# Taking the softmax sum from the value product of a causal attention kernel

## What was changed

The value product is turned round. Before, Vp is stationary and up to 512 columns of exponentials move; after, each 128x128 block of exponentials is stationary and 129 columns move: the 128 latent values and a column of ones, so that column 128 of the result is the softmax sum with the queries on the partitions. A head has two accumulators of one bank each (`oa` for query blocks 0 and 1, `ob` for 2 and 3). At the end of a half VectorE takes the reciprocal of the two sums and scales the two blocks; four transposes and a copy bring the head back to the layout that w_uv needs. The running sums, their ones product and the logarithm and exponential of ScalarE are gone. The planner has new constants and limits, and so gives another order to all engines.

```diff
+def columns_in(m, kb, half):
+
+    return max(0, 2 * half + 2 - max(2 * half, c0_of(m, kb) // 128))
+
+
+def last_with(m, h, half):
+
+    return tile_no(m, h, 16 * m + (8 * half + 7))
...
 PE, ACT, DVE, POOL = range(4)
-PACE = {PE: 1.003, ACT: 0.92, DVE: 0.917, POOL: 1.019}
+PACE = {PE: 0.9659, ACT: 0.92467, DVE: 0.91411, POOL: 1.0938}
...
-        "oe": [{ACT: 0.6, DVE: 0.69}, {PE: 1.1}, {ACT: 0.6, PE: 0.22}, {ACT: 0.64}, {DVE: 0.45}, {DVE: 0.69}],
+        "oe": [{DVE: 0.55}, {DVE: 0.55}, {PE: 0.3}, {DVE: 0.42}, {PE: 0.25}, {DVE: 0.69}],
...
+    if kind == "v":
+        return {PE: 0.057 * columns_in(m, block_of(m, it), st)}
...
-        return {"S": (0, 1, 2), "OT": (3, 4), "ez": (8, 9, 10)}.get(use[0], self.common)
+        return {"S": (0, 1, 2), "oa": (3,), "ob": (4,), "ez": (8, 9, 10)}.get(use[0], self.common)
...
-            after((("v", window_of(was), was), 0), (("r", window_of(was), was - was % 2), 0))
+            after((("v", window_of(was), was), 1))
...
-    elif kind == "r":
-        after((("k", m, b) if block_of(m, b) >= 16 * m else ("e", m, b + 1), 0))
-        h = head_of(m, b)
-        if block_of(m, b) == 0:
-            after((("oe", m, h - 2), RS) if h >= 2 else (("oe", m - 1, h + 2), RS))
-    elif kind == "oe" and st == 0:
-        after((("v", m, tile_no(m, b, key_blocks(m) - 1)), 0), (("r", m, tile_no(m, b, key_blocks(m) - 2)), 0))
-    elif kind == "oe" and st == 4 and b == 0:
+    elif kind == "oe" and st < 2:
+        after((("v", m, last_with(m, b, st)), st))
...
-RS = 1
-REST = {"xs": 0, "uk": -0.54314, "trq": 0.119491, "kvw": 1.73, "cn": 0, "cv": 0, "q": 0, "za": 0, "xkl": 0,
-        "kvs": 1.22, "trk": 1, "kv": 0.3, "end": 0.24607, "s": 0.3, "e": 0.3, "k": 0, "r": 0.3, "v": 0.3,
-        "epw": 0, "wc": 1.29695, "out": 0}
-LAG = 0.320508
+REST = {"xs": 0.098185, "uk": 0.3, "trq": 1, "kvw": 2, "cn": 1, "cv": 0, "q": -0.032591, "za": -0.03915,
+        "xkl": 3, "kvs": 1, "trk": 1, "kv": 0.031289, "end": 0.24607, "s": 0.31087, "e": 0.24418,
+        "k": -0.075139, "v": 0, "epw": 3, "wc": 0.84772, "out": 0}
+LIVE = {"cv": (13, 5), "q": (1, 1), "za": (1, 4), "kv": (3, 3), "wc": (9, 3), "out": (5, 2)}
+LAG = 0.32051
...
-    ones_f = A("ones_f", [128, 128], F32)
...
-    Vp = A("Vp", [128, 64, 128], BF16)
+    Vp = A("Vp", [128, 64, VW], BF16)
...
-    racc = [A("racc%d" % i, [128, 2, 512], F32) for i in range(2)]
+    On = [A("On%d" % i, [128, 4, 128], BF16) for i in range(2)]
+    rsum = [A("rsum%d" % i, [128, 4], F32) for i in range(2)]
...
                 h, kb = head_of(a, b), block_of(a, b)
-                c0 = c0_of(a, kb)
+                use = ("oa", "ob")[st]
                 if kb == 0:
-                    evacuated(pe, "OT", a, h)
-                if kb >= 16 * a:
-                    pe.wait_ge(*on("pm", a, b - b % 2))
-                else:
-                    pe.wait_ge(*on("pt", a, b))
-                pe.matmul(bank("OT", a, h)[:, c0:512], lhsT=Vp[:, kb, :], rhs=pt[:, b % NPT, c0:512], start=kb == 0,
-                          stop=kb == key_blocks(a) - 1).then_inc(*sig("pv", a, b))
-            elif kind == "oe" and st == 1:
-                evacuated(pe, "rs", a, b)
-                pe.wait_ge(*on("rtot", a, b))
-                pe.matmul(bank("rs", a, b)[:, :], lhsT=ones_f[:], rhs=racc[b % 2][:, 0, :], start=True,
-                          stop=True).then_inc(*sig("rs", a, b))
+                    evacuated(pe, use, a, h)
+                if st == 0:
+                    if kb >= 16 * a:
+                        pe.wait_ge(*on("pm", a, b - b % 2))
+                    else:
+                        pe.wait_ge(*on("pt", a, b))
+                ins = None
+                for q in range(max(2 * st, c0_of(a, kb) // 128), 2 * st + 2):
+                    ins = pe.matmul(bank(use, a, h)[:, 256 * (q % 2):256 * (q % 2) + 129],
+                                    lhsT=pt[:, b % NPT, 128 * q:128 * q + 128], rhs=Vp[:, kb, 0:129],
+                                    start=kb == 0 and q % 2 == 0, stop=b == last_with(a, h, st))
+                if b == last_with(a, h, st) and st == 0:
+                    ins.then_inc(*sig("oa_v", a, h))
+                elif st == 1:
+                    ins.then_inc(*sig("pv", a, b))
             elif kind == "oe" and st == 2:
+                evacuated(pe, "tro", a, b)
+                pe.wait_ge(*on("ob_n", a, b))
+                for q in range(4):
+                    ins = pe.transpose(out=bankb("tro", a, b)[:, q, :], in_=On[b % 2][:, q, :], identity=idb[:])
+                ins.then_inc(*sig("tro", a, b))
+            elif kind == "oe" and st == 4:
                 evacuated(pe, "uv", a, b)
                 pe.wait_ge(*on("OTb", a, b))
...
-                    act.wait_ge(*on("racc", ma, was - was % 2))
...
-            elif kind == "oe" and st == 0:
-                act.wait_ge(*on("pv", a, tile_no(a, b, key_blocks(a) - 1)))
-                if a or b >= 2:
-                    act.wait_ge(*on("uv", *((a, b - 2) if b >= 2 else (a - 1, b + 2))))
-                act.copy(out=OTb[b % 2][:], in_=bank("OT", a, b)[:, :]).then_inc(*sig("OTb", a, b))
-            elif kind == "oe" and st == 2:
-                act.wait_ge(*on("rs", a, b))
-                if b:
-                    act.wait_ge(*on("o1", a, b - 1))
-                elif a:
-                    act.wait_ge(*on("yaT", a - 1, 3))
-                act.activation(out=ry[:], in_=bank("rs", a, b)[:, :], func=AF.Ln, scale=1.0,
-                               bias=0.0).then_inc(*sig("lnr", a, b))
-            elif kind == "oe" and st == 3:
-                act.wait_ge(*on("lnr", a, b))
-                act.activation(out=ry[:], in_=ry[:], func=AF.Exp, scale=-1.0, bias=0.0).then_inc(
-                    *sig("rinv", a, b))
...
-                    tt(Vp[:, 4 * a:4 * a + 4, :], cst[gp][:, :, 0:128], bc(rcx[:], 2, 128), ALU.mult).then_inc(
+                    dve.memset(Vp[:, 4 * a:4 * a + 4, 128:VW], 1.0)
+                    tt(Vp[:, 4 * a:4 * a + 4, 0:128], cst[gp][:, :, 0:128], bc(rcx[:], 2, 128), ALU.mult).then_inc(
...
-            elif kind == "r":
-                h, kb = head_of(a, b), block_of(a, b)
-                c0 = c0_of(a, kb)
-                sums, two = racc[h % 2], pt[:, b % NPT:b % NPT + 2, c0:512]
-                if kb >= 16 * a:
-                    dve.wait_ge(*on("pm", a, b))
+            elif kind == "oe" and st < 2:
+                use, half = ("oa", "ob")[st], slice(2 * st, 2 * st + 2)
+                sums = rsum[b % 2][:, half]
+                o4 = bank(use, a, b)[:, :].rearrange("p (a b) -> p a b", a=2)
+                if st == 0:
+                    dve.wait_ge(*on("oa_v", a, b))
+                    if a or b >= 2:
+                        dve.wait_ge(*on("tro", *((a, b - 2) if b >= 2 else (a - 1, b + 2))))
                 else:
-                    dve.wait_ge(*on("pt", a, b + 1))
-                if kb == 0:
-                    if a or h >= 2:
-                        dve.wait_ge(*on("rs", *((a, h - 2) if h >= 2 else (a - 1, h + 2))))
-                    dve.tensor_copy(out=sums[:], in_=two).then_inc(*sig("racc", a, b))
-                else:
-                    dve.wait_ge(*on("racc", a, b - 2))
-                    tt(sums[:, :, c0:512], sums[:, :, c0:512], two, ALU.add).then_inc(*sig("racc", a, b))
-            elif kind == "oe" and st == 0:
-                dve.wait_ge(*on("racc", a, tile_no(a, b, key_blocks(a) - 2)))
-                tt(racc[b % 2][:, 0, :], racc[b % 2][:, 0, :], racc[b % 2][:, 1, :], ALU.add).then_inc(
-                    *sig("rtot", a, b))
-            elif kind == "oe" and st == 4:
+                    dve.wait_ge(*on("pv", a, last_with(a, b, 1)))
+                dve.reciprocal(out=sums, in_=o4[:, :, 128]).then_inc(*sig(use + "_r", a, b))
+                dve.wait_ge(*on(use + "_r", a, b))
+                tt(On[b % 2][:, half, :], o4[:, :, 0:128], bc(sums, 2, 128), ALU.mult).then_inc(
+                    *sig(use + "_n", a, b))
+            elif kind == "oe" and st == 3:
+                dve.wait_ge(*on("tro", a, b))
+                if a or b >= 2:
+                    dve.wait_ge(*on("uv", *((a, b - 2) if b >= 2 else (a - 1, b + 2))))
+                dve.tensor_copy(out=OTb[b % 2][:].rearrange("p (a b) -> p a b", a=4),
+                                in_=bankb("tro", a, b)[:, 0:4, :]).then_inc(*sig("OTb", a, b))
+            elif kind == "oe" and st == 5:
                 dve.wait_ge(*on("uv", a, b))
-                dve.wait_ge(*on("rinv", a, b))
-                tt(yo[:, b, :], bank("uv", a, b)[:, :], ry[:], ALU.mult).then_inc(*sig("o1", a, b))
-            elif kind == "oe" and st == 5:
-                dve.wait_ge(*on("o1", a, b))
-                tt(yo[:, b, :], yo[:, b, :], sza[:, a, b, :], ALU.mult).then_inc(*sig("yo", a, b))
+                tt(yo[:, b, :], bank("uv", a, b)[:, :], sza[:, a, b, :], ALU.mult).then_inc(*sig("yo", a, b))
```

(72 more changed lines are left out.)

## The computation

```python
q = (rms_norm(c_q, g_cq) @ w_uq).reshape(B, S, 4, 192)
kv = (rms_norm(c_kv, g_ckv) @ w_ukv).reshape(B, S, 4, 128 + 128)
k = concat([kv[..., :128], broadcast(k_pe)]);  v = kv[..., 128:]
q, k = rope(rms_norm(q, g_q)), rope(rms_norm(k, g_k))
s = einsum('bqhd,bkhd->bhqk', qb, k) / sqrt(192)         # causal mask
o_attn = einsum('bhqk,bkhd->bqhd', softmax(s), v)
y_attn = rms_norm(o_attn * silu(z_a), g_oa)
y_conv = rms_norm(cb * conv3(cc * cx) * silu(z_c), g_oc)
x = x + concat([y_attn, y_conv]) @ w_o
out = x + sigmoid(rms_norm(x, g_pl) @ w_plg) * (p @ w_pl)
```

## Where the time went without the edit

| | us |
|---|---|
| time, median of 3 runs (lowest to highest) | 957.66 (957.01 to 958.74) |
| span of the profiled execution, slowest core (all cores) | 954.3 (950.7 to 954.3) |
| TensorE matmul busy | 839.3 (88%) |
| VectorE busy | 765.6 (80%) |
| ScalarE busy | 719.8 (75%) |
| GpSimd busy | 253.7 (27%) |
| one float32 ones product L1036 in the chain that ended last | 0.86 |
| weight load of 128x128, L1031, mean | 0.098 |
| copy of a head's latent output on ScalarE, L1280, median of 16 | 0.592 |
| share of the chain that ended last: TensorE / ScalarE / VectorE / issue | 61% / 12% / 10% / 11% |

### Profiler output for the unedited kernel

The page is one execution under the profiler, slowest core; times in us unless marked ns, Lnnn a source line. Parts: engine busy times, 40 slices in busy tenths (PEclk is TensorE's granted clock), DMA queues, the critical chain, the costliest instruction groups (busy, mean ns, idle before and its releaser), DMA issues.

```text
span 954.3 us, 20438 instructions; the slowest of 8 cores (950.7 to 954.3 us)
## 1 busy us (share of the span) xinstructions
PE 839.3 (88%) x5145; PEld 456.8 (48%) x5228; DVE 765.6 (80%) x986; ACT 719.8 (75%) x1380; POOL 253.7 (27%) x283
## 2 busy tenths in 40 slices
PE   1769998998967887799988999999899999999986
PEld 1335665553555653655544455444444444444433
DVE  2856795848776998999898989998898776867886
ACT  3464769656756868799998989999896786877746
POOL 3000000000074782654553263530404001100300
PEclk9889999998998999899999999999999999999999
DMA  9982030034083431222250000008300024052112
GB/s 214 187 175 77 1 91 1 2 67 67 1 134 61 73 60 31 46 46 46 46 133 2 1 2 1 2 1 146 65 1 1 2 79 111 23 166 89 56 45 89
DMA packets 16526, 58.27 MB, mean 61 GB/s; under 512 B 2464, under 2 KB 2592, under 8 KB 13472
## 3 DMA queue, kind: packets, MB, share of 16 engines
q0 software_dynamic: 5328, 29.13, 18.5%
q1 hardware_dynamic: 11088, 27.83, 9.3%
HBM read 77.70 MB, written 8.39 MB: 90 GB/s over the span
## 4 chain that ended last, share of the span: by engine, by line
PE 61%; ACT 12%; issue 11%; DVE 10%; POOL 3%; DMA 1%; SPq 1%; ACTq 1%; DVEq 0%; POOLq 0%
PE bk L1018 9%; PE bk L1020 9%; PE bk L1031 9%; PE bk L871 8%; PE bk L882 5%; DVE racc L1328 5%; PE bk L1060 5%; ACT pt L1274 3%; PE bk L976 3%; PE bk L1087 3%; POOL pt L1631 2%; PE bk L977 2%; PE bk L990 1%; DMA wukv_f<-w_ukv 1%; PE bk L1036 1%
## 5 line engine op out<-in xcount | busy, mean ns | idle before, releaser
L1274 ACT ACTIVATE pt<-bk,rstdk 128x512 bf16<-128x512 f32 (+3 forms) x640 | 366.7, 635 | 51.8 <-DVE racc L1328 20.6
L1328 DVE TENSOR_TENSOR racc<-racc,pt 128x1024 f32<-128x1024 f32 (+3 forms) x304 | 349.3, 1149 | 42.2 <-ACT pt L1274 16.9
L1018 PE MATMUL bk<-QpT,KcT 128*128 128x512 bf16 (+3 forms) x617 | 211.8, 347 | 19.0 <-ACT pt L1274 12.6
L1020 PE MATMUL bk<-QrT,KrT 128*128 128x512 bf16 (+3 forms) x634 | 218.2, 349 | 3.0 <-ACT pt L1274 1.6
L1631 POOL TENSOR_TENSOR pt<-pt,maskb 128x256 bf16<-128x256 bf16 x128 | 140.7, 1111 | 232.7 <-ACT pt L1274 232.5
L1031 PE MATMUL bk<-pt,Vp 128*128 128x512 bf16 (+3 forms) x619 | 182.7, 348 | 9.6 <-POOL pt L1631 8.7
L1018 PEld LDWEIGHTS bk<-QpT,KcT 128*128 128x128 bf16 x640 | 62.2, 97 | 104.3 <-issue 67.1
L1031 PEld LDWEIGHTS bk<-pt,Vp 128*128 128x128 bf16 x640 | 61.4, 98 | 70.8 <-issue 16.0
L976 PE MATMUL bk<-w_kv,xk 128*128 128x192 bf16 x512 | 81.3, 255 | 2.2 <-ACT cst L1225 0.9
L1020 PEld LDWEIGHTS bk<-QrT,KrT 128*128 128x128 bf16 x640 | 62.6, 98 | 42.3 <-issue 4.5
L977 PE MATMUL bk<-xk 128*128 128x128 bf16 x512 | 79.8, 226 | 0.0
(11 more groups left out here) (185 smaller groups left out, 1376.8 us busy)
## 6 DMA issues: line engine op xcount, KB each, us to landing
xk<-x_kvT POOLq DMA_DIRECT2D x16, 1024.0 KB, 10.2
xo<-x_ownT SPq DMA_DIRECT2D x32, 260.0 KB, 4.4
outT<-outst SPq DMA_DIRECT2D x32, 256.0 KB, 2.0
x<-x_resT SPq DMA_DIRECT2D x3, 2048.0 KB, 10.6
s_w_o<-w_o POOLq DMA_DIRECT2D x1, 2048.0 KB, 16.7
s_w_plg<-w_plg POOLq DMA_DIRECT2D x1, 2048.0 KB, 29.2
x1z<-x_resT SPq DMA_DIRECT2D x1, 1536.0 KB, 9.9
posq_i<-pos_own SPq DMA_DIRECT2D x1, 1024.0 KB, 11.9
```

Of the source, the lines that this page charges most:

```text
L1018: pe.matmul(ps[:, c0:512], lhsT=KcT[:, kb * 128:(kb + 1) * 128], rhs=QpT[a][:, h, c0:512], start=True, stop=False)
L1020: pe.matmul(ps[:, c0:512], lhsT=KrT[:, kb * 128:(kb + 1) * 128], rhs=QrT[a][:, h, c0:512], start=False, stop=True).then_inc(*sig("s", a, b))
L1274: act.activation(out=pt[:, b % NPT, c0:512], in_=bank("S", a, b)[:, c0:512], func=AF.Exp, scale=rstdk[:, kb, h:h + 1], bias=0.0).then_inc( ...
L1328: return dve.tensor_tensor(out=out_, in0=a, in1=b, op=op)
```

## On the chip

New time over old: 0.9646, so faster.

The changed kernel took 923.91 us (median of 4 runs, 923.41 to 924.59) against 957.97 us (957.01 to 958.74): ratio 0.9646, 95% interval 0.9632 to 0.9661, 34 us less. The time before has one execution more than the table ahead of the change.

What follows compares the result with a forecast made beforehand. It took the VectorE running sums as the bound between about 250 and 700 us, TensorE after. 957.7 less 45 us of idle time and 5 us of TensorE work gives 908 us, range 888 to 932.

Steps and rivals of the forecast that it cites:

- VectorE, and ScalarE waiting for its sums: Between about 250 and 700 us: VectorE busy 88.49 and 91.92 of 100 us, chain of waits through the running sums.
- The row of VectorE's adds that it named: Running sums on VectorE: 349.3 us over the kernel, 304 adds that ScalarE often awaited before reusing a tile of exponentials.
- a tile's four products of 129 columns: Value product on TensorE: weight loads stay hidden, about 0.23 us a tile instead of 0.22, about 6 us more.
- Its rival: Attention stretch: each 129-column product takes 0.10 us, not 0.06; about 90 us more, about 995 us; slower given 0.04.
- 5 us less: Net TensorE work: ones products remove about 14 us, turned products add about 6, transposes about 4; roughly 5 us saved.
- The step that failed in size: TensorE's idle time between 253 and 700 us: 87 us estimated before, of which 45 us come back.
- ScalarE and TensorE have nearly equal work: Before 700 us, with ScalarE relieved by some 20 us: nearly equal work, so not all 87 idle us come back.
- give a little back: Accumulators with one bank per half, drained by VectorE between heads, lose a little of the gain; no size given.

## Looking back

### Why the kernel became faster, and why by 34 us and not 50

**The main cause is the work taken off VectorE.** The kernel before with its running sums cut to one column, in its own order and with the old product, took 935.5 us against 957.0: 21.5 of the 34 us. VectorE's busy time fell from 766 to 485 us in it. The changed kernel with the running sums put back took 977.2 against 923.9, 53 us more, and VectorE rose from 416 to 761 us; that is more than the price of the sums, as the planning constants of that kernel were chosen for one without them. The prediction said that VectorE, and ScalarE waiting for its sums, kept TensorE from its work between 250 and 700 us; that held. The row of VectorE's adds that it named shows VectorE's own waits. ScalarE's wait for the sums stands in the row of the exponentials in the kernel before (after the bars: busy us, mean ns; idle us, of which 20.6 ended by the sums):

```profile
L1274 ACT ACTIVATE pt<-bk,rstdk 128x512 bf16<-128x512 f32 (+3 forms) x640 | 366.7, 635 | 51.8 <-DVE racc L1328 20.6
```

Relieving VectorE also made GpSimd's masks faster (1.11 to 0.71 us), and in the kernel before they were 2% of the chain that ended last, the running sums 5%. No run tells the two parts of the 21.5 us apart. The other 12.5 us come from what is left of the change together (VectorE's remaining 71 us of narrow adds, 18 us less of ScalarE's work, the end of each head, the order) and were not split.

**The turned product is as cheap as predicted.** The prediction put a tile's four products of 129 columns, weight loads hidden, at about 0.23 us against 0.22. The trace after shows 0.23 us, 0.057 us for each product with its own weights. Its rival, that each would take the 0.10 us of a weight load, fell: the loads last 98 ns and are not seen in the pace. The Trainium skill (TensorE: Matmul & The Clock Gate, Back-to-back issue gap) puts a stream of load and product pairs of 128 columns at about 81 ns each, which would have added some 51 us over 2,176 products (an estimate from that page's figure less 57.5 ns); this case's trace disagrees, and the measurement decides. The same section's gap for a single product, 134 cycles for 128 columns, is what the trace does show, to within 2 ns.

On TensorE's work the prediction said 5 us less: sixteen ones products of 0.86 us are gone (13.8 us), 64 transposes at 0.055 us came (3.5 us), and the 2,176 turned products, four to a full tile and so 544 full tiles, at 0.23 instead of 0.2155 us add 8 us, which leaves 2 to 3 us less.

**The step that failed in size is the idle time given back.** The prediction estimated that TensorE stood idle for 87 us between 253 and 700 us, and took 45 of them to come back, plus 5 us of TensorE work saved, 50 in all; measured were 34. Its 908 us lay 16 us too low; the range, 888 to 932, held the time. Both terms can be estimated from the traces, by counting each product at the pace seen there (0.2155 us for 512 columns, 0.056 for 128, 0.026 for a single one) and filling in missing records from the weight loads. Products then fill about 793 us of the profiled span of 954 before and 790 of 923 after, so that about 27 us of idle time came back and not 45 (these are estimates; the two spans differ by 31 us). From 250 to 700 us some 78 us were idle, not 87, and 56 remain. From 250 to 350 us, where both kernels project keys, nothing came back (27 us idle before, 30 after); the gain lies from 350 to 700 us (51 and 25).

Two things held it back. One is ScalarE. The prediction said that ScalarE and TensorE have nearly equal work there; in attention alone a full exponential takes 0.70 us and the tile's products 0.66:

```profile
500.00:520.00 20.00, 19.83 (x176) 12.33 (x174) 3.43 (x5) 20.00 (x34) 0.67 (x1) 1.00 0.76 185
```

This is the changed kernel's first stretch of attention alone (columns: TensorE matmul, TensorE weight load, VectorE, ScalarE, GpSimd, clock, DMA share, GB/s): ScalarE is busy for all 20 us. With half of each exponential left out the changed kernel took 908.5 and 909.3 us, so ScalarE holds back about 15 us, close to the size of the miss. The other is the stretch where the keys are projected:

```profile
250.00:350.00 100.00, 82.77 (x945) 66.39 (x943) 62.66 (x121) 67.78 (x160) 59.15 (x84) 0.93 0.48 86
```

No engine is full there. Whether it is the chain of small steps of each key group was not tried.

**The granted clock had no term in the prediction.** In the kernel before TensorE waited 3.15 us for an exponential, until 359.5 us. From 360 to 365 us the granted clock was 0.66 on average, part of it at the lower of its two levels, and there products of 512 columns followed each other after 0.42 us instead of 0.22 (start us, duration us):

```profile
359.54 0.38 PE L1018 MATMUL bk<-QpT,KcT 128*128 128x512 bf16 x1 [3.15 <-ACT pt L1274]
...
363.58 0.63 PE L1018 MATMUL bk<-QpT,KcT 128*128 128x512 bf16 x1
364.00 0.51 PE L1020 MATMUL bk<-QrT,KrT 128*128 128x512 bf16 x1
```

The mean granted clock of the profiled core was 0.972 before and 0.979 after, which by the two levels is some 53 and 39 us at the lower one (an estimate). At half the pace, up to 7 of the 34 us may have come this way (an estimate); no run separates them.

**What the prediction left out is that the order had to follow.** It gave the replanning no term of its own. The changed instructions took 944.5 us (mean of two) in the order of before and 949.0 us when planned with the old constants, so 21 to 25 of the 34 us were lost without the new constants. They are worth nothing alone: in the kernel before they gave 1013.8 us, 56 us more, with the constant of the running sums set to 0 instead of 0.3. So the gains do not add; the order recovers what the new form would otherwise lose. Two losses are shown. First, with the old constants the value product ran 7 exponentials behind in 430 of 640 tiles, with 8 buffers, and ScalarE waited 55.0 us for buffers, against 14.0 us; letting value products go first took the wait to 22.7 us and the kernel from 949.0 to 936.5 us, though it moved the key groups too. Secondly, with one accumulator for each half of a head, TensorE stood 12.0 us in 14 waits for the drain; issuing two score tiles ahead took those to 3.5 us and the kernel from 944.5 to 937.3. The prediction's remark that the accumulators "give a little back" named this without a price. The last 13 us on either way to 923.9 were not separated among the other constants. The new plan differs in much: the last step of the last key group comes after 154 of 640 exponentials instead of 393, and the output work of the first three windows is issued among exponentials 384 to 490, not 519 to 640.

### What to carry to other kernels

When an engine beside the bottleneck is relieved, the gain ends at the next engine: compare the cost of one unit of work on each (here 0.70 us of ScalarE against 0.66 us of TensorE) before taking a share of the idle time. If a softmax sum can ride as one more column on a product that is made anyway, it costs next to nothing where the pace goes by columns (here 0.23 instead of 0.2155 us for a full tile). When a buffer changes its meaning (two heads become two halves), the order of issue may have to change with it (the new form took 944.5 us in the old order, 923.9 in its own), and an order tuned for one kernel can be worse than useless for the other (1013.8 us against 957).

### What the runs showed of the hardware

GpSimd's masks (128x256 bf16, two inputs) took 1.11 us while VectorE added the float32 running sums, and 0.70 us when it did not. The kernel before with the sums cut to one column had 0.71 us, and the changed kernel with the sums put back 1.06. Order and product form matter little: all seven kernels without full sums lie between 0.69 and 0.71, the three with them between 1.05 and 1.11 us. The Trainium skill (GPSIMD Engine Reference, Key points) says that GpSimd shares its SBUF interfaces with VectorE and contends with VectorE instructions that have two SBUF inputs, as these adds do; the runs agree. It was a cost of the sums that no row of VectorE shows.
